# Shared projection tiles as 512 + 512 + 16 columns instead of 390 + 390 + 260

## The chip, the cores and the metric

One Trainium2 chip, eight NeuronCores. The same program runs on every core with its own slice of data; the cores don't exchange anything. The metric is the device time of the slowest core in microseconds. Engines go by the names of the profile: PE is TensorE (PEld its weight loads), DVE VectorE, ACT ScalarE, POOL GpSimd, SP the queue that issues the DMAs.

## The reference

One encoder layer on x (1, 1024, 1024), fp32. After a layer norm one input projection feeds three mixers, whose outputs go through one output projection, a norm and a SwiGLU feed-forward block:

```python
h = layer_norm(x, ln_in_g, ln_in_b)
p = h @ w_in[l]
p_rw, p_na, p_mla = jnp.split(p, [RW_IN, RW_IN + NA_IN], -1)
o_rw = rwkv7_mixer(p_rw, ...)             # bidirectional delta-rule scan
o_na = neighbourhood_attention(p_na, ...)
o_mla = mla_attention(p_mla, ...)         # low-rank q and kv latents
mix = jnp.concatenate([o_rw, o_na, o_mla], -1) @ w_out[l]
h = layer_norm(DN_ALPHA * h + mix, ...)
ff = (jax.nn.silu(h @ w_gate) * (h @ w_up)) @ w_down
return layer_norm(DN_ALPHA * h + ff, ...)
```

The change lies in `p = h @ w_in`, in the keys and values of the RWKV scan and the kv latent of the latent attention.

## The kernel before

Each core makes 128 of the 1024 output tokens, and for that projects all tokens wherever keys and values of the whole sequence are needed. The tokens lie in 8 slots of 130 columns (128 tokens and a neighbour on either side), 1040 columns in all, normalised and transposed in SBUF as `hT` (128 partitions x 8 k-blocks x 1040). The core's own tokens are the last slot.

The projections are a list of tiles, `TILES`, of 128 output channels each; a tile comes with its column groups, of which each is one accumulation in a PSUM bank of its own. `LK0` to `LK7` and `LB` are one slot each (with weights that depend on the slot's direction). `SHARED` tiles (K0, K1, V0, V1, CKV) take all 1040 columns as three slots, three slots and two; `WINDOW` tiles (NK0, NK1, NV0, NV1) the last five slots as 390 + 260; `OWN` tiles the own slot. All are fp32. TensorE takes the tiles in the order of the list: for each k-block, then for each group, one matmul of the tile's weights for k on the group's columns. Tiles alternate between banks 0 to 2 and 3 to 5, and a tile waits only for the copy out of the tile two before it. The weights of six tiles are in a ring in SBUF that SP refills when a tile is done.

ScalarE copies a finished tile out of PSUM, one instruction for each group (line 635). Then come the tile's side products on TensorE (`SIDES`, banks 6 and 7): the decay and in-context rates behind K0, K1, V0 and V1 (line 1266), norms of the keys behind R0 (line 1270), the sum of squares of CKV behind NK0 (line 1274, in the groups of `SHARED`, each with a root on ScalarE at line 614; the third waits for the root of the first), and that of the query latent behind NK1 (line 1278, two columns). VectorE shifts the tokens of K0 to V1, takes running sums over the decays, and scales the keys with exponentials that ScalarE makes behind NK0 and NK1 (line 626). When the last projection is copied out and the keys are ready, the scans and the attentions start, in one order that a small planner in the program writes out; lines 1429 and 1433 are their first products on TensorE. The output projection and the feed-forward block (lines 1592 and 1578, passes of 512 columns) end the kernel.

The projection loop on TensorE, lines 1283 to 1290, is:

```python
for n, (name, groups) in enumerate(TILES):
    pe.wait_ge(w_in[n % RING], 16 * (n // RING + 1))
    if n >= 2:
        pe.wait_ge(*copied.at(TILES[n - 2][0]))
    for k in range(KT):
        for g, (first, cols) in enumerate(groups):
            mm = pe.matmul(psum[:, 3 * (n % 2) + g, 0:cols], w_ring[n % RING][:, k, :], hT[:, k, first:first + cols],
                           start=(k == 0), stop=(k == KT - 1))
```

Of the kernel before, what the change touches and what calls it, by code (L numbers as in the profile page):

```python
# [30 lines left out]
SLOTS = 8  # L31
OTHERS = 7
SCANS = 9
SW = P + 2
COLS = SLOTS * SW
LAST = COLS - 8 * P
OWN0 = 7 * SW
SHARED = [(0, 3 * SW), (3 * SW, 3 * SW), (6 * SW, 2 * SW)]
WINDOW = [(3 * SW, 3 * SW), (6 * SW, 2 * SW)]
OWN = [(OWN0, SW)]  # L40
TILES = ([(f"LK{s}", [(s * SW, SW)]) for s in range(SLOTS)] +
         [("LB", OWN), ("K0", SHARED), ("K1", SHARED), ("V0", SHARED), ("V1", SHARED), ("R0", OWN), ("CKV", SHARED), ("R1", OWN),
          ("GA", OWN), ("CQ0", OWN), ("NK0", WINDOW), ("CQ1", OWN), ("NK1", WINDOW), ("NQ0", OWN), ("NV0", WINDOW), ("NQ1", OWN),
# [60 lines left out]
def hybrid_encoder(nc, a, out, counts):  # L104
    with ExitStack() as ctx:
# [22 lines left out]
        def cst(name, n=1):  # L128
            return consts[:, C_AT[name] * P:(C_AT[name] + n) * P]
# [437 lines left out]
        def _(act):  # L567
# [31 lines left out]
            def side_result(side):  # L599
# [12 lines left out]
                elif kind == "kv":  # L612
                    first, w = SHARED[n]
                    ins = act.activation(lat_sq[:, first:first + w], b[:, 0:w], ACT.Sqrt, bias=eps_rms, scale=1.0 / P)
# [626 lines left out]
        def _(pe):  # L1241
# [12 lines left out]
            def side_product(side):  # L1254
# [16 lines left out]
                elif kind == "kv":  # L1271
                    pe.wait_ge(*squared.at("kv"))
                    first, w = SHARED[n]
                    mm = pe.matmul(b[:, 0:w], cst("ONES"), lat_sq[:, first:first + w], start=True, stop=True)
# [490 lines left out]
```

## Time and profile before

| | us |
|---|---|
| time, median of 3 runs | 621.6 (620.26 to 622.33) |
| profiled execution, span of the slowest core (0) | 646.8 |
| profiled execution, span of the fastest core (5) | 611.3 |
| TensorE busy, core 0 | 577.9 |
| VectorE / ScalarE / GpSimd busy, core 0 | 317.0 / 164.6 / 79.4 |

The spans run from the first to the last instruction of a core; for the profiled execution no other time than these spans is there. Its cores differ in the clock that TensorE was granted, and the slower ones lie above the median of the runs, which were timed apart from it. Busy is the time in which an engine had an instruction in work; matmuls are pipelined, so a busy TensorE can still be waiting for weights. The chain that ended last is followed back from the last instruction to what released each step. In a row of stretches the bounds and the length are followed by the busy times of PE, PEld, DVE, ACT and POOL with their instructions, then the granted clock, the DMA share and GB/s.

### The profile page before, as it was taken

The page shows a single profiled execution, that of the slowest core. Times are in us where ns is not written, and L with a number is a line of the kernel's source. Part 1 is how long each engine was busy: PE and PEld are TensorE (multiplying, and loading weights), DVE is VectorE, ACT ScalarE, POOL GpSimd, SP SyncE. Part 2 cuts the span into 40 slices and gives each one's busy share as a digit, 9 for nine tenths or more (in the row PEclk, how much of TensorE's full clock was granted, in tenths as well). Part 3 has the DMA queues.
Part 4 walks back from the last instruction along what each step waited for, and adds up shares of the span by engine and source line. Part 5 has one row for each costly group of instructions (what it writes and reads, how often), then busy time and mean ns, then how long its engine had stood idle before and what let it go on. Part 6 is the DMA issues. An engine that isn't in the chain of part 4 may idle for free.

```text
span 646.8 us, 8871 instructions; the slowest of 8 cores (611.3 to 646.8 us)
## 1 busy us (share of the span) xinstructions
PE 577.9 (89%) x2918; PEld 422.9 (65%) x2918; DVE 317.0 (49%) x821; ACT 164.6 (25%) x382; POOL 79.4 (12%) x76
## 2 busy tenths in 40 slices
PE   0789999989999888899879899997997789999994
PEld 0687666666767677887767887885895334444461
DVE  5723331179657567766677578668735220000003
ACT  2812222050144231335243242341112010000001
POOL 0000000010034152024111313140300000000000
PEclk9898888868888879989999799997998979999999
DMA  8968111020410410024000000000202999999700
GB/s 253 314 171 270 33 33 32 1 81 1 130 34 1 122 59 2 2 65 182 1 2 1 2 2 2 1 1 2 99 1 82 311 330 320 323 325 326 257 0 33
DMA packets 25883, 67.96 MB, mean 105 GB/s; under 512 B 1824, under 2 KB 4256, under 8 KB 25712
## 3 DMA queue, kind: packets, MB, share of 16 engines
q1 hardware_dynamic: 25840, 67.39, 32.5%
q8 instruction: 26, 0.43, 0.3%
q14 instruction: 17, 0.14, 0.1%
HBM read 66.86 MB, written 0.52 MB: 104 GB/s over the span
## 4 chain that ended last, share of the span: by engine, by line
PE 78%; DVE 10%; issue 5%; ACT 4%; DMA 1%; DVEq 0%; ACTq 0%; SPq 0%
PE psum L1289 25%; PE psum L1592 12%; PE psum L1416 12%; PE psum L1578 6%; PE psum L1424 3%; DVE arena L1126 3%; PE psum L1353 3%; PE psum L1328 2%; PE psum L1532 2%; PE psum L1251 2%; PE psum L1439 2%; PE psum L1266 1%; PE psum L1340 1%; DVE arena L1088 1%; DMA arena<-in_x 1%
## 5 line engine op out<-in xcount | busy, mean ns | idle before, releaser
L1289 PE MATMUL psum<-arena 128*128 128x130 f32 (+2 forms) x624 | 161.3, 429 | 1.4 <-DVE arena L849 1.4
L1289 PEld LDWEIGHTS psum<-arena 128*128 128x128 f32 x624 | 113.9, 219 | 46.7 <-issue 37.8
L1416 PE MATMUL psum<-arena 128*128 128x128 f32 (+2 forms) x864 | 115.1, 284 | 16.0 <-DVE arena L1126 7.7
L1416 PEld LDWEIGHTS psum<-arena 128*128 128x128 f32 (+1 forms) x864 | 105.5, 196 | 29.4 <-issue 27.4
L1592 PE MATMUL psum<-arena 128*128 128x512 f32 (+1 forms) x192 | 79.9, 572 | 1.7 <-DVE arena L1211 1.7
L546 POOL TENSOR_TENSOR arena<-arena,consts 128x512 f32<-128x512 f32 x45 | 57.1, 1273 | 190.0 <-PE psum L1416 126.1
L1592 PEld LDWEIGHTS psum<-arena 128*128 128x128 f32 x192 | 37.0, 195 | 40.7 <-issue 40.0
L1126 DVE STREAM_TRANSPOSE arena<-arena 32x128 f32<-32x128 f32 x180 | 54.5, 303 | 6.6
L1221 DVE TENSOR_TENSOR arena<-psum,arena 128x512 f32<-128x512 f32 (+1 forms) x6 | 3.9, 648 | 102.6 <-PE psum L1592 102.6
L635 ACT ACTIVATE arena<-psum 128x130 f32<-128x130 f32 (+2 forms) x39 | 13.3, 380 | 129.6 <-PE psum L1289 129.6
L1578 PE MATMUL psum<-arena 128*128 128x512 f32 x88 | 38.8, 593 | 0.8 <-ACT arena L777 0.8
L1251 PE MATMUL psum<-consts,arena 128*128 128x128 f32 (+1 forms) x72 | 12.0, 339 | 21.2 <-ACT arena L576 20.8
L1578 PEld LDWEIGHTS psum<-arena 128*128 128x128 f32 x88 | 16.6, 190 | 21.1 <-issue 21.1
L861 DVE TENSOR_SCALAR arena<-arena,stats 128x1024 f32<-128x1024 f32 x4 | 3.0, 753 | 55.4 <-ACT arena L635 55.4
L1424 PE MATMUL psum<-arena 64*128 64x128 f32 x176 | 25.3, 304 | 2.4 <-DVE arena L1088 2.4
L783 ACT ACTIVATE arena<-psum 128x512 f32<-128x512 f32 (+1 forms) x6 | 3.4, 562 | 88.3 <-PE psum L1592 88.3
L1251 PEld LDWEIGHTS psum<-consts,arena 128*128 128x128 f32 (+1 forms) x72 | 11.4, 185 | 21.7 <-issue 21.7
L1424 PEld LDWEIGHTS psum<-arena 64*128 64x128 f32 x176 | 21.8, 205 | 5.8 <-issue 4.4
L1049 DVE TENSOR_TENSOR arena<-psum,consts 128x256 f32<-128x256 f32 x44 | 16.5, 419 | 13.0 <-PE psum L1424 12.8
L865 DVE SCALAR_TENSOR_TENSOR arena<-arena,par 128x128 f32<-128x128 f32 x80 | 21.9, 347 | 1.1
L1353 PE MATMUL psum<-arena 128*128 128x128 f32 (+1 forms) x168 | 21.4, 281 | 0.5 <-ACT arena L692 0.5
L1353 PEld LDWEIGHTS psum<-arena 128*128 128x128 f32 x168 | 20.4, 197 | 0.8 <-issue 0.6
(243 smaller groups left out, 676.5 us busy)
## 6 DMA issues: line engine op xcount, KB each, us to landing
arena<-in_w_in SPq DMA_DIRECT2D x25, 512.0 KB, 5.6
arena<-in_w_down SPq DMA_DIRECT2D x22, 512.0 KB, 14.8
arena<-in_w_gate SPq DMA_DIRECT2D x5, 2048.0 KB, 20.3
arena<-in_w_up SPq DMA_DIRECT2D x5, 2048.0 KB, 22.9
arena<-in_x SPq DMA_DIRECT2D x8, 512.0 KB, 9.4
arena<-in_w_out SPq DMA_DIRECT2D x8, 512.0 KB, 9.3
arena<-in_rows SPq DMA_DIRECT2D x6, 512.0 KB, 14.3
arena<-in_lora SPq DMA_DIRECT2D x9, 256.0 KB, 6.7
```

The lines of the kernel that those rows point to most:

```text
L546: pool.tensor_tensor(grp[buf(g)]["LV"][slot], grp[buf(g)]["NT"], cst(mask).unsqueeze(1).to_broadcast([P, 4, P]), ALU.mult).then_inc(*scan_ ...
L635: ins = act.activation(proj[name][:, first:first + w], psum[:, 3 * (n % 2) + g, 0:w], ACT.Copy)
L865: v.scalar_tensor_tensor(out=dst[:, s], in0=p3[:, s, first:first + P], scalar=pcol(mu, SLOTS * j + s), in1=dst[:, s], op0=ALU.mult, op1=AL ...
L1049: ins = v.tensor_tensor(dst[:, e::2], b4[:, 2 * j:2 * j + 2], mask2, ALU.mult)
L1126: ins = v.transpose(dst[rows, :, rows], src[rows])
L1251: mm = pe.transpose(psum[:, k, P * j:P * j + rows], x_ring[t][0:rows, P * k:P * k + P], ident[0:rows, 0:rows])
L1289: mm = pe.matmul(psum[:, 3 * (n % 2) + g, 0:cols], w_ring[n % RING][:, k, :], hT[:, k, first:first + cols], start=(k == 0), stop=(k == KT ...
L1353: mm = pe.matmul(psum[:, 4, 0:64 if what == "na" else P], prob_t[:, P * s:P * s + P], right, start=(s == 0), stop=(s == keys - 1))
L1416: mm = pe.matmul(b[0:cols, width * h:width * h + width], left(h), right(h), start=True, stop=True)
L1424: mm = pe.matmul(b[:, P * (2 * j + hp):P * (2 * j + hp) + P], x[rows, hp, g], y[rows, hp, at_y], start=True, stop=True)
L1578: mm = pe.matmul(psum[:, 2 + hf], act_t[:, n % 2, i - tiles[0]], w_down[i][:, HALF * hf:HALF * hf + HALF], start=(i == 0), stop=(i == FT - 1))
L1592: mm = pe.matmul(psum[:, 4 + 2 * (n % 2) + j, 0:w], mix_t[:, k], ff_ring[s][:, w * k:w * k + w], start=(k == 0), stop=(k == KT - 1))
```

## The change

One line: the column groups of the shared tiles. The groups still cover columns 0 to 1039 in three pieces and three banks; a bank holds 512 fp32 columns. `SLOTS * SW - 1024` is 16. `WINDOW` and `OWN` stay. What reads `SHARED` follows: the projection loop, ScalarE's copies out of PSUM, and the three kv side products with their roots (lines 613 and 1273).

```diff
 OWN0 = 7 * SW
-SHARED = [(0, 3 * SW), (3 * SW, 3 * SW), (6 * SW, 2 * SW)]
+SHARED = [(0, 512), (512, 512), (1024, SLOTS * SW - 1024)]
 WINDOW = [(3 * SW, 3 * SW), (6 * SW, 2 * SW)]
 OWN = [(OWN0, SW)]
```

## Rows read from the trace of the kernel before

**Rows 1.** The page, core 0: span, TensorE, clock in 40 slices, chain by line.

```profile
span 646.8 us, 8871 instructions; the slowest of 8 cores (611.3 to 646.8 us)
...
PE 577.9 (89%) x2918; PEld 422.9 (65%) x2918; DVE 317.0 (49%) x821; ACT 164.6 (25%) x382; POOL 79.4 (12%) x76
...
PEclk9898888868888879989999799997998979999999
...
PE 78%; DVE 10%; issue 5%; ACT 4%; DMA 1%; DVEq 0%; ACTq 0%; SPq 0%
PE psum L1289 25%; PE psum L1592 12%; PE psum L1416 12%; PE psum L1578 6%; PE psum L1424 3%; DVE arena L1126 3%; PE psum L1353 3%; PE psum L1328 2%; PE psum L1532 2%; PE psum L1251 2%; PE psum L1439 2%; PE psum L1266 1%; PE psum L1340 1%; DVE arena L1088 1%; DMA arena<-in_x 1%
```

**Rows 2.** Cores: span and mean granted TensorE clock.

```profile
core 0: 646.8 us, clock 0.911
core 1: 637.4 us, clock 0.930
...
core 4: 611.4 us, clock 0.970
core 5: 611.3 us, clock 0.973
```

**Rows 3.** Chain of work, core 4, shared tiles: start us, us, what, instructions.

```profile
63.46 1.98 PE psum L1266 x16
65.44 14.20 PE psum L1289 x48
79.63 1.98 PE psum L1266 x16
81.61 14.20 PE psum L1289 x48
```

**Rows 4.** The same chain on core 0.

```profile
69.89 2.35 PE psum L1266 x16
72.24 17.29 PE psum L1289 x48
```

**Rows 5.** Stretches inside a shared tile, core 4, then core 0: busy us, clock.

```profile
82.00:95.00 13.00, 13.00 (x46) 8.43 (x45) 4.46 (x17) 0.99 (x4) 0.00 (x0) 1.00 0.03 10
...
93.00:108.00 15.00, 15.00 (x43) 9.35 (x42) 3.35 (x13) 0.12 (x1) 0.00 (x0) 0.81 0.00 0
```

**Rows 6.** Groups of instructions by line and shape, core 4: count, busy us, mean ns.

```profile
L1289 PE MATMUL psum<-arena 128*128 128x390 f32 x224 | 85.5, 492 | 0.0
L1289 PE MATMUL psum<-arena 128*128 128x260 f32 x144 | 43.3, 382 | 0.0
```

**Rows 7.** Chain, core 4: passes of 512 columns in the feed-forward block.

```profile
507.75 6.87 PE psum L1592 x16
```

**Rows 8.** Timeline, core 0, weight loads in a shared tile: start, us, idle before.

```profile
92.33 0.22 PEld L1289 LDWEIGHTS psum<-arena 128*128 128x128 f32 x1 [0.18 <-issue]
92.73 0.22 PEld L1289 LDWEIGHTS psum<-arena 128*128 128x128 f32 x1 [0.18 <-issue]
...
93.53 0.76 PEld L1289 LDWEIGHTS psum<-arena 128*128 128x128 f32 x3 [0.18 <-issue]
94.46 0.22 PEld L1289 LDWEIGHTS psum<-arena 128*128 128x128 f32 x1 [0.18 <-issue]
```

**Rows 9.** Timeline, core 4, passes and weight loads around line 1278.

```profile
164.62 0.38 PE L1289 MATMUL psum<-arena 128*128 128x260 f32 x1
164.84 0.50 PE L1278 MATMUL psum<-consts,arena 128*128 128x2 f32 x4
...
164.62 0.63 PEld L1278 LDWEIGHTS psum<-consts,arena 128*128 128x128 f32 x4
165.17 0.30 PEld L1289 LDWEIGHTS psum<-arena 128*128 128x128 f32 x2
...
164.84 0.19 PEld L1278 LDWEIGHTS psum<-consts,arena 128*128 128x128 f32 x1
```

**Rows 10.** Timeline, core 4, the kv side products and their roots.

```profile
152.95 1.07 ACT L614 ACTIVATE arena<-psum,stats 128x390 f32<-128x390 f32 x2
...
153.79 0.68 PE L1274 MATMUL psum<-arena,consts 128*128 128x260 f32 x2 [0.56 <-ACT arena L614]
```

**Rows 11.** Waits of VectorE and TensorE, then a tile's copies, core 4.

```profile
DVE arena L861 <- ACT arena L635: 10.5, 1, 10.5
DVE arena L915 <- ACT arena L626: 6.3, 2, 4.7
...
PE psum L1429 <- DVE stats L938: 1.2, 1, 1.2
...
95.96 1.16 ACT L635 ACTIVATE arena<-psum 128x390 f32<-128x390 f32 x3 [12.97 <-PE psum L1289]
```

## The prediction

> **What bounds the kernel now.** I read the page first: TensorE is busy for 89% of the span and makes 78% of the chain of work that ended last, and line 1289, the input projections, is the largest line of that chain with 25% [rows 1]. The list of cores comes next, because the span of the page (646.8 us) is not the time that was measured (621.6 us): cores 4 and 5 took 611 us at a mean clock of 0.97, the other six 637 to 647 us at 0.91 to 0.93 [rows 2]. So I read each stage twice, on core 4 and on core 0. On core 4 the chain through the projections holds nothing but TensorE: one shared tile of 48 passes in 14.20 us, 1.98 us of side products, the next tile, and so on [rows 3]; on core 0 the same with 17.29 us [rows 4]. In a stretch inside a tile TensorE is busy for all of it on both cores; the clock is 1.00 on the one and 0.81 on the other, and DMA is all but idle [rows 5]. So in this stage a nanosecond of TensorE is a nanosecond of the end, if what follows keeps pace.
>
> **What the change removes and adds.** The code has 312 projection matmuls, the trace 624 passes of line 1289: each fp32 matmul is two passes, each with a weight load of its own. The groups by shape fit: 390 columns x224 are 160 of the five shared tiles and 64 of the window tiles, 260 columns x144 are 80 and 64 [rows 6]. The number of instructions stays: 5 tiles x 8 k x 3 groups x 2 passes = 240 passes. Per k, four passes of 390 and two of 260 become four of 512 and two of 16. The columns are 1040 as before, so streaming alone gives no gain and no loss; what counts is what a pass costs beside its columns.
>
> *A 512 pass.* 16 of them took 6.87 us [rows 7]: 429 ns each, 0.839 ns a column. By that a 390 pass is 327 ns and a 260 pass 218 ns: 4 x 327 + 2 x 218 = 1744 ns per k, x8 = 13.95 us. The tile has 14.20 us, so 0.25 us are its start and end (the first load, the wait after the last pass), and there is nearly no fixed cost per pass that longer passes could save. This is why I expect no gain from the 512s.
>
> *A 16 pass.* No pass so thin with full weights stands in this stage. The columns would take 16 x 0.839 = 13 ns. But weights are loaded for each pass. On core 0 the loads of a shared tile can be seen apart: a load of 0.22 us, 0.18 us of idle, the next load 0.40 us after the one before, which is the length of a 390 pass there; three loads run together only beside the shorter 260 passes, where the step from 93.53 to 94.46 holds one 390 pass and two of 260, so 0.267 us each [rows 8]. The weights lie in SBUF, so nothing outside keeps the loader waiting: it starts one load when a pass starts, and no second one. Then a pass of few columns lasts as long as the load of the next. The nearest row is the side product of line 1278 on core 4, four passes of 2 columns with 128x128 weights right behind a 260 pass: the loads begin at 164.62 (beside the 260 pass), 164.84, and two more; the load after these four begins at 165.17 [rows 9]. The three steps from 164.84 to 165.17 are 0.11 us each, not the 2 ns of two columns. The bounds for a 16 pass are thus 13 ns (load hidden) and 190 ns (the whole recorded load, 0.19 us, laid bare); I take 111 ns, as the 2-column row is the nearest in shape, and the clock there is 1.00 as in the stage on core 4.
>
> The Trainium skill bears on this in two places of "TensorE: Matmul & The Clock Gate". Its section "Back-to-back issue gap" lists some 60 cycles (25 ns) for matmuls of 1 to 64 columns; by that alone a k would cost 4 x 429 + 2 x 25 = 1766 ns and the whole change +0.9 us. Its section "LDWEIGHTS (loading the stationary operand)" gives columns / 1.2 ns, 107 ns for 128, whatever the rows; the 0.11 us of this trace agree with the second and not with the first.
>
> *The sum at clock 1.00.* Per k 4 x 429 + 2 x 111 = 1938 ns, x8 = 15.50 us, plus 0.25 us of start and end = 15.75 us, less up to 0.10 us since the last thin pass has no load of its own tile behind it: 15.65 to 15.75 against 14.20, +1.45 to +1.55 us. I take 1.5, x5 tiles = +7.5 us.
>
> *The sum at clock 0.81.* A 512 pass is 429/0.8125 = 528 ns at most (525 without its fixed 2 ns), a thin one 111/0.8125 = 137 ns (16 side passes of 128 columns there, 2.35 us, are 147 each with their start [rows 4]): 4 x 525 + 2 x 137 = 2374 per k, against 4 x 400 + 2 x 267 = 2134 [rows 8]: +240, x40 = +9.6 us.
>
> **What moves with it.** SHARED also cuts the sum of squares of CKV ("kv") in three. Two groups grow by 122 columns, 4 passes x 102 ns = +0.41 us; the third shrinks, 2 x (218 - 111) = -0.21 us. The third waits 0.56 us for ScalarE's root of the first group, 0.53 us long on 390 columns [rows 10], and starts later by the 0.2 us of the first group and 0.1 us of a longer root: +0.3 - 0.2 = +0.1 us net. ScalarE's copies out of PSUM have the same columns in the same three instructions; they lie beside the next tile, which writes the other three banks, and cost nothing. If that cover went, they would cost the 1.16 us of three copies per tile [rows 11], but a tile that becomes longer only covers more. No DMA is added; the weight ring is refilled when a tile ends, later by what the tile is longer.
>
> Is the delay absorbed behind? VectorE waits 10.5 us for the copy of a tile, so the token shifts follow TensorE. Later it waits twice, 6.3 us together, for exponentials that ScalarE makes only behind the projections NK0 and NK1, which all five shared tiles precede. From there its own chain ends just after TensorE's: TensorE waits 1.2 us for it before the scans [rows 11]. All of that moves with TensorE, so nothing takes the delay up: I count it in full.
>
> The profiled execution would go from 646.8 to about 656.5 us on core 0 and from 611.4 to 619.0 us on core 4 (7.5 + 0.1). The measured 621.6 us lie 10.2 above core 4 and 25.2 below core 0, and what lies around a span isn't shown; I take the clock of core 4 as the nearer: 621.6 + 7.6 = 629.2 us.
>
> **The rivals.**
> 1. *Loads are hidden.* If the loader could fill weights two passes ahead, a thin pass would cost its 13 ns: 4 x 429 + 2 x 13 = 1742 per k against 1744, no change: about 621.7 us (622.5 with the 25 ns above). It decides at the point where the load for the pass after next may start before the next pass does. For it: a 512 pass has room for three loads beside it. Against it: the idle 0.18 us after each load, and the 0.11 us steps [rows 8, 9].
> 2. *The low clock holds in the measured runs.* +9.6 + 0.1: 631.3 us. For it: six of eight cores had 0.81 in this stage, and the slowest core is measured. Against it: their spans are far above 621.6.
> 3. *The whole load is laid bare* at each thin pass, 190 ns: 4 x 429 + 2 x 190 = 2096 per k, +352, x40 = +14.1: 635.7 us. Against it: the 2-column steps.
> 4. *The clock rises.* Thin passes leave the array nearly idle for 222 of 1938 ns. If the measured slowest core has 0.81 in the five tiles and would then be granted 1.00, each goes from 17.29 to 15.7 us, -1.6 x 5 = -8 us: 613.7 us. Against it: two cores have 1.00 with TensorE just as busy [rows 5], so being busy isn't all that sets it.
>
> **How the numbers follow.** Forecast 0.64 (its own range 627.5 to 630.5), low clock 0.17, load laid bare 0.05, loads hidden 0.10, clock rises 0.04. The range holds the first three: down to 625 us, since the three runs differ by 2 us and the stretches of lower clock later in the span [rows 1] may fall elsewhere, and up to 635 for the third. What lies outside is loads hidden and clock rises, 0.14. About 0.3% (1.9 us) is what a measurement of this kernel can tell from no change: faster 0.04, same 0.10, slower 0.86.
>
> **What would show it.** In the profile after, a shared tile on the chain is 15.7 us at clock 1.00 (or 19.2 at 0.81) instead of 14.20 (17.29); line 1289 has 160 passes of 512 and 80 of 16, and the loads show two steps of 0.11 us in each k; the side product of kv waits as long as before; the wait of line 1429 for VectorE stays near 1.2 us. A tile of 14.2 us would make the load argument wrong, one of 17 us the step of 0.11; a tile of 15.7 with a smaller end to end would mean that something behind took the delay up.

## The result and the profile after

The changed kernel took 627.26 us (median of 7 runs) against 619.8 us for the kernel before beside it: 1.0114 times as long, 95% interval 1.0083 to 1.0144, or +7.1 us (+5.1 to +8.9). Two of its seven runs, 654 and 682 us, in which cores of one die had a lower clock, are left out of that ratio. The forecast was +7.6 us from 621.6 to 629.2. The profiled execution of the changed kernel took 624.46 us, of which the slowest core's span is 622.3, so 2.2 us lie around the span. The cores of the changed kernel (span and mean clock), to set beside [rows 2]:

```profile
core 2: 622.3 us, clock 0.968
core 3: 616.4 us, clock 0.976
...
core 7: 616.9 us, clock 0.976
```

All eight cores are close together here, so I read core 7 of the changed kernel against cores 4 and 5 of the kernel before, which had the same clock of 1.00 in the projections. The groups by shape of line 1289 on core 7 show the two forms that took the place of most of [rows 6] (count, busy us, mean ns):

```profile
L1289 PE MATMUL psum<-arena 128*128 128x512 f32 x160 | 77.6, 612 | 0.0
...
L1289 PE MATMUL psum<-arena 128*128 128x16 f32 x80 | 11.6, 221 | 0.0
```

The chain of work on core 7 through the shared tiles (start us, us, what), which answers to [rows 3]:

```profile
67.20 1.98 PE psum L1266 x16
69.18 15.62 PE psum L1289 x48
84.81 1.98 PE psum L1266 x16
86.78 15.62 PE psum L1289 x48
```

A tile takes 15.62 us where it took 14.20, and the side products between the tiles 1.98 us as before. The stretch that holds the end of one tile and the start of the next (columns as in [rows 5]) has TensorE busy for all of it at clock 1.00:

```profile
84.00:96.00 12.00, 12.00 (x48) 6.98 (x47) 5.36 (x18) 3.26 (x11) 0.00 (x0) 1.00 0.14 44
```

Where the 1.42 us are spent is seen in the weight loads of a tile, core 7 of the changed kernel (timeline, as [rows 8]):

```profile
70.94 0.41 PEld L1289 LDWEIGHTS psum<-arena 128*128 128x128 f32 x3 [0.24 <-issue]
71.59 0.19 PEld L1289 LDWEIGHTS psum<-arena 128*128 128x128 f32 x1 [0.24 <-issue]
72.02 0.19 PEld L1289 LDWEIGHTS psum<-arena 128*128 128x128 f32 x1 [0.24 <-issue]
72.45 0.19 PEld L1289 LDWEIGHTS psum<-arena 128*128 128x128 f32 x1 [0.24 <-issue]
72.88 0.41 PEld L1289 LDWEIGHTS psum<-arena 128*128 128x128 f32 x3 [0.24 <-issue]
```

One k repeats every 1.94 us (70.94 to 72.88), the 1938 ns of the forecast. Beside a 512 pass there is one load of 0.19 us, then 0.24 us without one: the loader has time for a second and doesn't start it. Where the two thin passes stand, three loads follow each other in 0.41 us, that is two steps of 0.11 us, and TensorE can't go faster than they do.

Behind the projections nothing gave the time back. The first and last starts of four lines on TensorE, core 5 before, then core 7 after: the side products behind K0 (line 1266), the first product of the scans (1429), and the feed-forward block (1592, 1578). Columns: duration in ns (min/median/max), first and last start in us, forms.

```profile
L1266 PE MATMUL psum<-arena x72: 272/272/373, 67.1 to 119.2; 64*128 64x128 f32 x72
L1429 PE MATMUL psum<-consts,arena x4: 243/251/251, 191.4 to 191.8; 128*128 128x2 f32 x4
L1592 PE MATMUL psum<-arena x192: 379/592/1192, 483.6 to 591.4; 128*128 128x512 f32 x160, 128*128 128x256 f32 x32
L1578 PE MATMUL psum<-arena x88: 592/592/667, 514.3 to 602.7; 128*128 128x512 f32 x88
```

```profile
L1266 PE MATMUL psum<-arena x72: 272/272/373, 67.1 to 123.6; 64*128 64x128 f32 x72
L1429 PE MATMUL psum<-consts,arena x4: 243/251/251, 197.2 to 197.5; 128*128 128x2 f32 x4
L1592 PE MATMUL psum<-arena x192: 379/592/1193, 489.5 to 597.2; 128*128 128x512 f32 x160, 128*128 128x256 f32 x32
L1578 PE MATMUL psum<-arena x88: 592/592/667, 520.1 to 608.5; 128*128 128x512 f32 x88
```

Both reach the end of K0 at 67.1. From there to the scans it was 124.3 us and is 130.1, +5.8; K1, V0 and V1 make 3 x 1.42 of it, the rest lies around CKV and the kv side products (below). From the scans to the feed-forward block it is 292.2 and 292.3 us, and from there to the last product 119.1 and 119.0. With K0's own tile, counted at 1.42, the sum is +7.2 us by these starts. The waits behind the tiles say the same; core 7 after, beside [rows 11]:

```profile
PE psum L1429 <- DVE stats L938: 1.2, 1, 1.2
...
DVE arena L861 <- ACT arena L635: 47.4, 4, 12.0
DVE arena L915 <- ACT arena L626: 7.7, 2, 5.8
```

TensorE waits 1.2 us for VectorE ahead of the scans, as before; VectorE only waits longer for the exponentials (7.7 instead of 6.3 us in two waits) and for the copies (47.4 us in four waits, where core 5 before had 41.6).

The kv side products are the one place where the trace goes the other way than forecast. Core 4 before, then core 7 after:

```profile
151.75 1.48 PE L1274 MATMUL psum<-arena,consts 128*128 128x390 f32 x4
...
154.31 3.92 PE L1289 MATMUL psum<-arena 128*128 128x130 f32 x23
```

```profile
161.32 1.88 PE L1274 MATMUL psum<-arena,consts 128*128 128x512 f32 x4
...
162.52 1.68 ACT L614 ACTIVATE arena<-psum,stats 128x512 f32<-128x512 f32 x3
...
163.46 0.36 PE L1274 MATMUL psum<-arena,consts 128*128 128x16 f32 x2 [0.26 <-ACT arena L614]
163.69 1.58 PE L1289 MATMUL psum<-arena 128*128 128x130 f32 x12
```

From the first product to the next projection it was 2.56 us (151.75 to 154.31) and is 2.37 (161.32 to 163.69): -0.19 instead of +0.1. The root of the first group starts 1.20 us after the first product in both, 152.95 in [rows 10] and 162.52 here. It isn't the product that it waits for: ScalarE first copies NK0 out. So the third group starts 2.14 us behind the first product instead of 2.04, by the longer root alone, and the longer first two groups fill a part of its wait: 0.26 us are left of 0.56.

Some of that gain comes back behind the kv products. The chain, core 4 before, then core 7 after:

```profile
123.81 28.12 PE psum L1289 x128
...
154.47 10.53 PE psum L1289 x48
```

```profile
131.86 29.64 PE psum L1289 x128
...
163.82 10.64 PE psum L1289 x48
```

Between the two pieces, from 151.93 to 154.47 and from 161.50 to 163.82, the kv products take 2.32 us instead of 2.54, but the 48 projection passes behind them take 0.11 us longer: -0.1 us net. The 128 passes ahead, from CKV to NK0, are 1.52 us longer, 0.10 more than K1, V0 or V1. CKV is the one shared tile with another projection right behind its last thin passes, and 0.10 us is about one load; that this is the reason is not tested. With K0 counted like K1 the trace gives 4 x 1.42 + 1.52 - 0.1 = 7.1 us, and the times +7.1.

### The profile page after: what moved, and what is told of

Same layout as the page of the kernel before. It is cut to its first block, busy times and chain, and to the rows that moved or that the text cites. A ratio compares the mean times of both kernels' runs of the same rounds, so it can differ in the third digit from the quotient of the medians.

```text
span 622.3 us, 8871 instructions; the slowest of 8 cores (616.4 to 622.3 us)
## 1 busy us (share of the span) xinstructions
PE 550.1 (88%) x2918; PEld 393.0 (63%) x2918; DVE 316.5 (51%) x821; ACT 163.4 (26%) x382; POOL 79.5 (13%) x76
## 4 chain that ended last, share of the span: by engine, by line
PE 77%; DVE 11%; issue 6%; ACT 4%; DMA 1%; DVEq 0%; ACTq 0%; SPq 0%
PE psum L1289 23%; PE psum L1592 13%; PE psum L1416 12%; PE psum L1578 6%; PE psum L1424 3%; DVE arena L1126 3%; PE psum L1353 3%; PE psum L1328 2%; PE psum L1532 2%; PE psum L1251 1%; PE psum L1439 1%; PE psum L1266 1%; DMA arena<-in_x 1%; PE psum L1340 1%; DVE arena L1088 1%
## 5 line engine op out<-in xcount | busy, mean ns | idle before, releaser
L1289 PE MATMUL psum<-arena 128*128 128x130 f32 (+4 forms) x624 | 144.3, 392 | 1.4 <-DVE arena L849 1.4
L1289 PEld LDWEIGHTS psum<-arena 128*128 128x128 f32 x624 | 94.0, 194 | 50.9 <-issue 39.7
L1416 PEld LDWEIGHTS psum<-arena 128*128 128x128 f32 (+1 forms) x864 | 104.1, 194 | 30.0 <-issue 28.0
L1592 PEld LDWEIGHTS psum<-arena 128*128 128x128 f32 x192 | 36.9, 195 | 40.7 <-issue 39.9
L635 ACT ACTIVATE arena<-psum 128x130 f32<-128x130 f32 (+4 forms) x39 | 13.3, 380 | 112.3 <-PE psum L1289 112.3
L1578 PEld LDWEIGHTS psum<-arena 128*128 128x128 f32 x88 | 16.6, 190 | 21.1 <-issue 21.1
L861 DVE TENSOR_SCALAR arena<-arena,stats 128x1024 f32<-128x1024 f32 x4 | 3.0, 753 | 47.4 <-ACT arena L635 47.4
L1424 PE MATMUL psum<-arena 64*128 64x128 f32 x176 | 24.0, 291 | 2.4 <-DVE arena L1088 2.4
L741 ACT ACTIVATE arena<-psum,stats 64x64 f32<-64x64 f32 x56 | 17.3, 308 | 13.7 <-PE psum L1490 13.1
```

The source lines that it names most:

```text
L741: ins = act.activation(dst, b[rows, P * hp + 64 * e:P * hp + 64 * e + 64], ACT.Copy, scale=half_on[rows, c, hp, g:g + 1])
L1416: mm = pe.matmul(b[0:cols, width * h:width * h + width], left(h), right(h), start=True, stop=True)
L1424: mm = pe.matmul(b[:, P * (2 * j + hp):P * (2 * j + hp) + P], x[rows, hp, g], y[rows, hp, at_y], start=True, stop=True)
L1578: mm = pe.matmul(psum[:, 2 + hf], act_t[:, n % 2, i - tiles[0]], w_down[i][:, HALF * hf:HALF * hf + HALF], start=(i == 0), stop=(i == FT - 1))
L1592: mm = pe.matmul(psum[:, 4 + 2 * (n % 2) + j, 0:w], mix_t[:, k], ff_ring[s][:, w * k:w * k + w], start=(k == 0), stop=(k == KT - 1))
```

## The experiments

The theory: weights are loaded one pass ahead and no further, so a pass of fewer columns than its successor's weights need time for lasts as long as that load, 0.11 us for 128 weight columns. The rivals: loads are hidden and the 512 passes, or groups that begin inside a slot, cost the time; or a thin pass has a fixed price of its own, whatever is loaded. All runs but the repeat of the change and the version at the end are read mainly by the length of a shared tile at clock 1.00. The first four ran on one chip, where the kernel before took 637.6 to 647.5 us from run to run, so differences of a few us in the whole time are not resolved there. Half of the weights in the thin matmul, the repeat of the change and the version at the end ran on a second chip, half of the weights in all passes on a third. Where an interval could be made, it stands.

**Groups of 512 + 400 + 128.**

```diff
-SHARED = [(0, 512), (512, 512), (1024, SLOTS * SW - 1024)]
+SHARED = [(0, 512), (512, 400), (912, 128)]
```

> Groups 512 + 400 + 128: three unequal groups with a 512, but the thinnest pass is as long as a weight load (128 columns, 107 ns against 111). Load theory: per k 2 x 429 + 2 x 336 + 2 x 111 = 1752 ns against 1744 to 1750 before, so a shared tile of 14.2 us and the kernel as before within 0.1%. Rival (passes of 512 columns, or groups that don't begin at a slot, cost more): at least half of the +7 us stays, +3.5 us or more, and a tile of 14.9 us or more.

Chain, core 7:

```profile
84.58 14.22 PE psum L1289 x48
```

14.22 us, and 641.7 against 644.0 us in all. With a 512 group, three unequal groups and starts inside a slot the tile is as long as before. The 512s and the uneven cut cost nothing, and the thin group costs nothing from 128 columns on.

**Groups of 512 + 464 + 64.**

```diff
-SHARED = [(0, 512), (512, 512), (1024, SLOTS * SW - 1024)]
+SHARED = [(0, 512), (512, 464), (976, 64)]
```

> Groups 512 + 464 + 64. Load theory: a pass of 64 columns streams for 54 ns but takes the 111 ns of the next load, so per k 2 x 429 + 2 x 390 + 2 x 111 = 1860 ns, 110 more than before: tile 15.0 us, +4.4 us in all (+0.7%), between before and the change. Rival (a thin pass has a fixed extra of some 98 ns beside its columns, whatever they are): 54 + 98 = 152 ns, tile 15.6 us, +7 us. Rival (loads are hidden, the loss comes from the 512s): one 512 group instead of two, +3.5 us with passes of 64 columns at 54 ns.

Chain, core 7:

```profile
87.89 15.02 PE psum L1289 x48
```

15.02 us against 15.0 of the theory, 15.6 of the fixed extra. A thin pass costs what its columns fall short of a load, not a fixed sum on top of them. The whole, 645.1 against 644.0 us, is inside the spread and tells nothing.

**The thin matmul twice.**

```diff
-                        mm = pe.matmul(psum[:, 3 * (n % 2) + g, 0:cols], ...,
-                                       start=(k == 0), stop=(k == KT - 1))
+                        for again in range(2 if cols < P else 1):
+                            mm = pe.matmul(psum[:, 3 * (n % 2) + g, 0:cols], ...,
+                                           start=(k == 0 and not again), stop=(k == KT - 1 and (again == 1 or cols >= P)))
```

> As the change, but each matmul on the 16 columns is issued twice, so those 16 columns come out doubled. Load theory: 16 more thin passes in a tile, 111 ns each, +1.78 us: tile 17.4 us, 8.9 us more than the change, +16 us (2.6%) against before. Rival (loads are hidden, thin passes cost their 13 ns to 25 ns): +0.2 to 0.4 us per tile, 1 to 2 us more than the change, +8 to 9 us against before.

**The thin matmul for the first k alone.**

```diff
                     for g, (first, cols) in enumerate(groups):
+                        if cols < P and k:
+                            continue
                         mm = pe.matmul(psum[:, 3 * (n % 2) + g, 0:cols], ...,
-                                       start=(k == 0), stop=(k == KT - 1))
+                                       start=(k == 0), stop=(k == KT - 1 or cols < P))
```

> As the change, but the matmul on the 16 columns is issued for the first k-block alone: the sums of those 16 columns leave out seven of eight k-blocks. 70 of the 80 thin passes are gone. Load theory: 14 x 111 ns = 1.56 us less per tile, tile 14.06 us, 7.8 us less than the change, 0.7 us less than before. Rival (loads are hidden and the loss lies in the 512 passes or at the tile's ends): 14 x 13 ns = 0.2 us less per tile, tile 15.4 us, still +6 us against before.

Chains, core 7, of the doubled kernel and of the one without:

```profile
76.20 17.41 PE psum L1290 x64
```

```profile
85.45 14.15 PE psum L1291 x34
```

16 more thin passes make a tile 1.79 us longer (17.41 against 15.62), 0.112 us each; 14 fewer make it 1.47 us shorter, 0.105 us each, where 1.56 was expected (the tile now ends behind a 512 pass; that its end is longer for that is a guess). The doubled kernel took 659.6 against 644.0 us, +15.5 where +16 was expected and +8 to +9 if loads were hidden. The other took 640.1, 3.9 less than the kernel before where 0.7 less was expected. With runs of the kernel before from 637.6 to 647.5 beside them both are rough, and the tile is what is read.

**Half of the weights in the thin matmul.** The first try to change the load alone.

```diff
                     for g, (first, cols) in enumerate(groups):
-                        mm = pe.matmul(psum[:, 3 * (n % 2) + g, 0:cols], w_ring[n % RING][:, k, :], ...
+                        m = 64 if cols < P and 0 < k < KT - 1 else P
+                        mm = pe.matmul(psum[0:m, 3 * (n % 2) + g, 0:cols], w_ring[n % RING][:, k, 0:m], ...
```

> As the change, but the matmul on the 16 columns takes only the first 64 weight columns in k-blocks 1 to 6: for the other 64 output channels those 16 columns leave out six of eight k-blocks. Load theory: the first thin pass of a k lasts as long as the load of the second, which is half as long now (54 instead of 111 ns), the second as long as the full load for the next 512 pass (111 ns as before): 6 x 57 ns = 0.34 us less per tile, 15.28 us, 1.7 us less than the change. Rival (a thin pass has a floor of 111 ns of its own, whatever is loaded): 15.62 us, no difference from the change.

Chain and weight loads, core 7:

```profile
94.30 16.78 PE psum L1290 x48
```

```profile
77.95 0.19 PEld L1290 LDWEIGHTS psum<-arena 128*128 128x128 f32 x1 [0.24 <-issue]
78.38 0.19 PEld L1290 LDWEIGHTS psum<-arena 128*128 128x128 f32 x1 [0.24 <-issue]
79.33 0.52 PEld L1290 LDWEIGHTS psum<-arena 128*64 128x64 f32 x4 [0.76 <-issue]
80.08 0.19 PEld L1290 LDWEIGHTS psum<-arena 128*128 128x128 f32 x1 [0.24 <-issue]
```

Both expectations fell: the tile became longer, 16.78 us, and the kernel 1.0201 times as long as before (1.0146 to 1.0256). The load of 64 columns begins 0.95 us after the one before it (78.38 to 79.33), where a load in the change follows after 0.43: it isn't started beside the 512 pass but behind it. On the way back there is a wait too: taken apart, the row of four has its second load of 64 columns at 79.39 and the next one of 128 at 79.55, 0.16 us later, where the two of 64 are 0.06 apart. A change in the number of weight columns thus cost time on either side, and the run can't tell the theories apart.

**Half of the weights in all passes of the shared tiles**, so that neighbours have the same form.

```diff
                     for g, (first, cols) in enumerate(groups):
-                        mm = pe.matmul(psum[:, 3 * (n % 2) + g, 0:cols], w_ring[n % RING][:, k, :], ...
+                        m = 64 if groups is SHARED else P
+                        mm = pe.matmul(psum[0:m, 3 * (n % 2) + g, 0:cols], w_ring[n % RING][:, k, 0:m], ...
```

> As the change, but all passes of the shared tiles take only the first 64 of the 128 weight columns, so half of the output channels of K0, K1, V0, V1 and CKV are left out, and no pass of a tile differs from its neighbour in weight columns. Load theory: a load is 54 ns, the 512 passes stay at 429 ns, the thin ones at 54 to 57 ns: 8 x (4 x 429 + 2 x 57) = 14.64 us, with the tile's start and end 14.7 to 14.8 us instead of 15.62. Rival (a thin pass has a floor of 111 ns of its own, whatever is loaded): 15.5 to 15.6 us.

Chain and weight loads, core 7:

```profile
89.83 14.77 PE psum L1290 x48
```

```profile
74.35 0.14 PEld L1290 LDWEIGHTS psum<-arena 128*64 128x64 f32 x1 [0.29 <-issue]
74.78 0.25 PEld L1290 LDWEIGHTS psum<-arena 128*64 128x64 f32 x3 [0.29 <-issue]
75.33 0.14 PEld L1290 LDWEIGHTS psum<-arena 128*64 128x64 f32 x1 [0.29 <-issue]
```

14.77 us. The columns that stream are the same, the passes are the same, only the loads are half as long and the output has half of the rows: three of them take 0.25 us (two steps of 0.055) where they took 0.41 (two of 0.11), and the tile is 0.85 us shorter. The length of a thin pass thus goes with the weight columns that are loaded, and the floor of 111 ns falls. Whether it is the pass's own load or the next one that counts, this run can't tell, as all loads of a tile are alike in it; the run before was to tell it and didn't. The time of this kernel (644.7 us, against a single 635.8 of the kernel before) is not read: half of the channels are left out, its cores had clocks of 0.92 to 0.95, and why it is no shorter stays open.

**The change again, on the second chip.** Nothing is edited.

> The change once more, beside the others on one chip. Load theory: shared tiles of 15.62 us at clock 1.00 and of 19.2 us at 0.81, +7 us against before where the shared tiles run at 1.00, up to +9.6 us where they run at 0.81. Rival (the clock rises with the thin passes): a gap of less than +5 us where the tiles before run at 0.81.

Chain, core 7:

```profile
91.64 15.62 PE psum L1289 x48
```

1.0096 (1.0063 to 1.0128) against 640.7 us, +6.2 us (+4.0 to +8.2). Tiles of 15.62 us again. That covers the +7 of clock 1.00 and leaves out the +9.6 of 0.81. The kernel before has no profile on this chip, but the version below leaves K1, V0 and V1 as they were, and was profiled here. Its chain, core 7:

```profile
87.00 14.20 PE psum L1295 x48
```

K1 and V0 take 14.20 us on all eight cores there and 15.62 on all eight here, 1.42 apart again. Tiles without a thin pass thus ran at clock 1.00 on every core as well, and nothing on this chip speaks for the rival in which thin passes raise the clock.

**A version for the same stage.** The experiments say: take columns away, but let no pass become thinner than a load. CKV and the window tiles are read without the neighbour columns, so these can be left out of them (K and V need them for the token shift).

```diff
+INNER = [(0, 512), (4 * SW, 512)]
+INNER_WINDOW = [(3 * SW, 512), (7 * SW, P)]
-... ("CKV", SHARED) ... ("NK0", WINDOW), ("NK1", WINDOW), ("NV0", WINDOW), ("NV1", WINDOW)
+... ("CKV", INNER) ... ("NK0", INNER_WINDOW), ("NK1", INNER_WINDOW), ("NV0", INNER_WINDOW), ("NV1", INNER_WINDOW)
-                 ... "NK0": [("kv", g) for g in range(3)]
+                 ... "NK0": [("kv", g) for g in range(2)]
+                        right = hT[:, k, first:first + cols]
+                        if groups in (INNER, INNER_WINDOW):
+                            right = hT[:, k, first:first + cols // P * SW].rearrange("p (s c) -> p s c", c=SW)[:, :, 1:P + 1]
...
```

> The kernel before with the halo columns left out where nothing reads them: CKV as 2 x 512 columns (8 slots of 128 within the 130), the window tiles as 512 + 128, and two kv side products instead of three. No pass is thinner than a weight load. Load theory: CKV 32 x 429 ns + 0.0 = 13.74 us instead of 14.00, each window tile 16 x (429 + 111) = 8.65 instead of 8.75 (x4 = -0.4), the kv side products 1.9 instead of 2.55 us; -1.3 us in all (-0.2%). Rival (reading columns with gaps slows a pass): CKV as long as before or longer, and the kernel the same or slower.

Timeline, CKV on core 4 of the kernel before, then on core 7 of this one (start us, us, passes):

```profile
123.65 14.16 PE L1289 MATMUL psum<-arena 128*128 128x390 f32 x48
```

```profile
129.03 13.90 PE L1295 MATMUL psum<-arena 128*128 128x512 f32 x32
```

CKV is 0.26 us shorter, as worked out, with 16 passes fewer; columns read with a gap of two cost nothing that can be seen. The 96 passes that hold NV0 and NV1 took 21.05 us on core 7 where core 4 before had 21.19, both at clock 1.00: -0.14 of the -0.2 expected. NK0, NK1 and the kv products lie in stretches of lower clock there (0.81 to 0.94) and are not read. The whole took 0.9972 times as long as before (0.9946 to 0.9997), -1.8 us (-3.5 to -0.2) where -1.3 were expected. It beats both kernels, the one before by little; the upper end of the interval is close to 1.

## Why the prediction was right, and where it missed

*What bounds the stage, and the 512 passes: held.* TensorE is busy throughout and its time is the chain's; a tile with a 512 group and no thin one is 14.22 us, so the longer passes brought and cost nothing.

*The thin pass: held, with its size.* 111 ns were taken between 13 and 190; the loads step by 0.11 us, doubling and removing gave 0.112 and 0.105 us a pass, and halving the load halved the step. The loads-hidden rival asked for a tile of 14.2 us, the laid-bare one for about 17: both fell. The fixed price fell with 64 columns and with the half weights in all passes. That the load which counts is the next pass's was read from the loads' order alone; no run separates it from the pass's own.

*The sum of a tile: 0.08 us too high.* +1.5 was taken, +1.42 measured. The term is the start and end, 0.25 us "less up to 0.10 us": by the tile's 15.62 and 8 x 1938 ns, 0.12 us of it are left, so it shrank by 0.13. Over K0 to V1 that is 0.3 us; around CKV +1.52 came out.

*The kv side products: wrong sign.* The step "starts later by the 0.2 us of the first group" failed: the first root waits for ScalarE's copy of NK0 and not for the product, so only its own longer work, 0.1 us, counts, against 0.2 for the thinner third group. -0.1 us came out instead of +0.1, and the third group's wait, which was to stay as long as before, halved. Together with the tiles that is the 7.1 us of the trace and of the times against 7.6 forecast.

*The clock: the choice held, its argument only in part.* In the changed kernel's profile the shared tiles ran at 1.00, and both comparisons gave a difference that fits clock 1.00 and not the +9.7 of 0.81. What clock the timed runs of the kernel before had in this stage is not on record, so the choice rests on that fit. And I put all of the 10.2 us between the measured time and core 4's span down to what lies around a span; that is 2.2 us in the execution after. Much of the rest may be that the slowest of eight cores is measured: after the change they lie 5.9 us apart (616.4 to 622.3). What the change costs at 0.81 wasn't tried and stays an estimate; no run shows the fixed 2 ns in its 525 ns either.

*Nothing takes the delay up: held.* Scans and feed-forward block are as long as before to 0.1 us. The forecast time of 629.2 us lies 1.9 above the measured median, nearly all of it because the kernel before took 619.8 us beside it and not 621.6. The median of 627.26 is inside the range of 625 to 635, but 0.2 us below the forecast's own 627.5 to 630.5. The third rival's 635.7 us lay just above the 635 that was meant to hold it.

## What to carry to other kernels

Before cutting a matmul into as wide groups as fit, look at the thinnest group that is left: with a weight load for each pass and one load ahead, a pass of this fp32 kernel costs the longer of its columns and a load, and 16 columns cost as much as 128. With hardly any fixed price per pass, 390 + 390 + 260 loses nothing against 512s; what is worth removing is columns that aren't needed, and passes thinner than a load. A lead of this sort is tested quickest by the length of one tile at one clock in the trace, which here showed 0.1 us where whole times differed by 10.

## What the runs showed of the hardware that I had not expected

A load with another number of weight columns (64 beside 128) was not started beside the running pass: it began 0.95 us after the load before it instead of 0.43, and a tile with such changes in six of its eight k was 1.16 us longer (16.78 against 15.62) although less was loaded. With 64 columns in all passes the loads ran ahead again. And the shared tiles ran at clock 0.81 on six cores in one execution and at 1.00 on all eight in another, with TensorE busy throughout in both ([rows 5] and the stretch of the changed kernel). The groups don't decide that: K1, V0 and V1 with the groups of the kernel before ran at 1.00 on all eight cores too, in the version at the end of the experiments.
